# Opening with both means and the third product first, grams and substitution of the first token half inside W_in: one reordered decoder-layer kernel

### Which function is being tuned?

```
h = x + 0.5 * swiglu(rms_norm(x, norm_ffn1), w1, w3, w2)     # x: 1024 tokens x 1024 features, D_FF = 2816
n = rms_norm(h, norm_mix)
z = n @ w_in                                                 # 1792 RWKV columns, 1024 gMLP columns
y_rwkv = rwkv7_group(z[..., :RWKV_COLS], ...)                # shift, rates, decays, delta-rule recurrence, 8 heads x 64
y_sgu = chunked_sgu_group(z[..., RWKV_COLS:], ...)
h = h + concat(y_rwkv, y_sgu) @ w_out
h = h + 0.5 * swiglu(rms_norm(h, norm_ffn2), ...)
h = h + sigmoid(rms_norm(h, norm_ple) @ w_ple_gate) * (p @ w_ple)
out = rms_norm(h, norm_final)
```

### What does the change do?

Opening. TensorE does both means first, then the products of units 0 and 1 in the order 1, 2, 3, 5, 6, then 4 and 7 (before: mean, product 1 of unit 0, mean, then 1, 2, 5, 6, 7, 4, 3). Product 3 reads x itself, not a combination. Unit 1's weights are loaded between the two halves of x, and their sums, high and low parts are made before the inversion of the first mean. Half 1's squares go around the root of half 0. The reads and the parts of unit 2 are reordered to fit.

W_in. The key norms, their spreading, the cumulated decays and the scaled keys of the first token half come earlier, all four grams of that half and the load of its blocks come behind tile 8 of half 0, and the substitution's first steps run between the last tiles of half 1; the rest follows W_in.

```diff
     steps = win(0) + win(1, [("keep",)]) + [("tanh", 0), ("tanh", 1)]
-    steps += win(2, rates[0][:2] + both("ksq", 0), rates[0][2:]) + rates[1][:2] + both("kks", 0) + rates[1][2:]
-    steps += win(3, decays[:2] + both("ksq", 1), decays[2:half]) + both("kks", 1)
-    steps += win(4, both("ksq", 2)) + both("kks", 2) + both("ksq", 3)
-    steps += [("wsplit", 7), ("win", 5, 0), *both("kks", 3), ("knorm", 0), ("shift", 5, 0), ("knorm", 1), ("win", 5, 1), ("shift", 5, 1)]
+    steps += win(2, rates[0][:2] + both("ksq", 0), rates[0][2:]) + decays[:2] + both("kks", 0)
+    steps += win(3, both("ksq", 1)) + both("kks", 1)
+    steps += win(4, both("ksq", 2)) + both("kks", 2) + both("ksq", 3) + rates[1] + decays[2:half] + both("kks", 3)
     first, second = spread
-    steps += [("wsplit", 8), ("win", 6, 0), *first[0], *first[1], *first[2], ("win", 7, 0), ("shift", 6, 0), *first[3], cum[0],
-              ("shift", 7, 0), pbk[0], ("win", 8, 0), cum[1], pbk[1], ("shift", 8, 0), cum[2]]
-    steps += [("win", 6, 1), pbk[2], cum[3], grams[0], ("shift", 6, 1), *second[0], *second[1], pbk[3], decays[half], decays[half + 1],
-              ("win", 7, 1), grams[1], grams[2], *second[2], ("shift", 7, 1), decays[half + 2], decays[half + 3], *second[3],
-              grams[3], ("sub_load", 0), cum[half], ("win", 8, 1), ("shift", 8, 1), pbk[half], cum[half + 1], ("win_end",)]
-    steps += [turned[0], pbk[half + 1], cum[half + 2], gram[0], grams[half], pbk[half + 2], cum[half + 3], values[0],
-              grams[half + 1], pbk[half + 3], own_tiles[0], turned[1], grams[half + 2], gram[1], grams[half + 3], ("sub_load", 1)]
+    steps += [("wsplit", 7), ("knorm", 0), cum[0], ("win", 5, 0), ("knorm", 1), cum[1], ("shift", 5, 0), *first[0], *first[1],
+              ("win", 5, 1), *first[2], *first[3], ("shift", 5, 1), ("wsplit", 8), pbk[0], ("win", 6, 0), cum[2], pbk[1], ("shift", 6, 0),
+              ("win", 7, 0), cum[3], pbk[2], ("shift", 7, 0), pbk[3], ("win", 8, 0), grams[0], grams[1], grams[2], grams[3], ("sub_load", 0),
+              ("shift", 8, 0), *second[0], *second[1], decays[half], decays[half + 1], ("win", 6, 1), *second[2], *second[3], ("shift", 6, 1),
+              decays[half + 2], decays[half + 3], cum[half], ("win", 7, 1), pbk[half], cum[half + 1], ("shift", 7, 1), pbk[half + 1], cum[half + 2],
+              *sub[0][:2], ("win", 8, 1), ("shift", 8, 1), *sub[0][2:5], cum[half + 3], pbk[half + 2], ("win_end",)]
+    begin = [turned[0], gram[0], pbk[half + 3], grams[half], own_tiles[0], values[0], grams[half + 1], turned[1], gram[1], grams[half + 2],
+             grams[half + 3], ("sub_load", 1)]
+    steps += merge(begin, sub[0][5:13], 0.67)
     early = [p_turned[1], own_tiles[1], values[1]]
...
-    steps += merge(early, sub[0], 2.6)
+    steps += merge(early, sub[0][13:], 1.6)
...
-    UP_ORDER = [(v, p) for ps in ((1, 2), (5,), (6,), (7,), (4,), (3,)) for v in (0, 1) for p in ps]
+    UP_ORDER = [(v, p) for ps in ((1,), (2,), (3,), (5,), (6,), (4, 7)) for v in (0, 1) for p in ps]
...
-    READ_ORDER = [(v, op) for ops in (("u2", "c11", "u4"), ("u3", "c22"), ("c21",), ("c12",)) for v in (0, 1) for op in ops]
+    READ_ORDER = [(v, op) for ops in (("u2", "c11"), ("u4", "c12"), ("u3", "c22"), ("c21",)) for v in (0, 1) for op in ops]
...
                 sp.dma_start(*x_part(h, q)).then_inc(x_ready[h][q], 16)
-            for f in range(2):
-                load_up(1, f)
+                if h == 0:
+                    for f in range(2):
+                        load_up(1, f)
...
             pe.wait_ge(made, 8)
-            mean_squares(0)
-            up_product(*UP_ORDER[0])
-            mean_squares(1)
-            for v, p in UP_ORDER[1:]:
+            for h in range(HALVES):
+                mean_squares(h)
+            for v, p in UP_ORDER:
                 up_product(v, p)
...
                 square_x(0, q)
+            for piece in range(3):
+                high_up(1, piece)
+            for q in range(2):
+                square_x(1, q)
             root_x(0)
-            for q in range(X_PARTS):
+            for q in range(2, X_PARTS):
                 square_x(1, q)
             high_plain(1, 0, 0)
-            high_up(1, 0)
+            root_x(1)
             high_plain(2, HK, 0)
             copy_first(0)
-            high_up(1, 1)
-            high_up(1, 2)
-            root_x(1)
-            high_sum(5)
-            high_sum(6)
+            high_plain(3, HK, 1)
             copy_first(1)
-            high_sum(4)
-            high_sum(7)
-            high_plain(3, HK, 1)
+            for p in (5, 6, 4, 7):
+                high_sum(p)
...
             up_sums(0)
             for piece in range(3):
                 low_up(0, piece)
+            up_sums(1)
+            for piece in range(3):
+                low_up(1, piece)
             dve.wait_ge(vecs_ready, 16)
             invert_x(0)
-            for k in range(HK):
+            for k in range(HK + 2):
                 scale_x(0, k)
             low_plain(1, 0, 0)
+            for k in range(HK + 2, KD):
+                scale_x(0, k)
+            invert_x(1)
+            low_plain(2, HK, 0)
             for k in range(HK, KD):
-                scale_x(0, k)
-            up_sums(1)
-            low_plain(2, HK, 0)
-            low_up(1, 0)
-            invert_x(1)
-            for k in range(HK):
+                scale_x(1, k)
+            for k in range(2):
+                scale_x(1, k)
+            low_plain(3, HK, 1)
+            for k in range(2, HK):
                 scale_x(1, k)
             sum_x(5)
...
```

More of the change, by code:

```diff
@@ L248, in build @@
     X_SUM = {5: 1, 6: 2, 4: 3, 7: 4}
-    X_HIGH = {1: 1, 2: 2, 5: 3, 6: 4, 4: 5, 7: 6, 3: 7}
-    X_LOW = {1: 1, 2: 2, 5: 3, 6: 4, 7: 5, 4: 6, 3: 7}
+    X_SCALED = {1: HK, 2: KD, 3: KD + HK}
+    X_HIGH = {p: i + 1 for i, p in enumerate((1, 2, 3, 5, 6, 4, 7))}
+    X_LOW = {p: i + 1 for i, p in enumerate((1, 2, 3, 5, 6, 4, 7))}
+    HIDDEN_OF = [("c11", "c12", "c22", "c21")] + [HIDDEN] * (GROUPS - 1)
     MIX_ORDER = [(h, k) for k in range(KD) for h in range(HALVES)]
@@ L1611, in root_x, with high_plain @@
                 act.activation(x_rs[:, h, :], psum[:, 4 + h, :], ACT.Sqrt, bias=rms_eps[:]).then_inc(norm["rooted"], 1)
[L1613 to L1617, removed]
+            def high_plain(p, k, h):
+                act.wait_ge(x_in["scaled"], X_SCALED[p])
+                copy(b_high[p][:], xs[:, k:k + HK, half(h)], x_in["high"])
             def high_sum(p):
@@ L1646, in silu @@
             def silu(g, i):
-                act.wait_ge(ffn["read"], READ_AT[2 * g, HIDDEN[i]])
-                tile = silu_tile[HIDDEN[i][1:]]
+                act.wait_ge(ffn["read"], READ_AT[2 * g, HIDDEN_OF[g][i]])
+                tile = silu_tile[HIDDEN_OF[g][i][1:]]
                 act.activation(tile, tile, ACT.Silu).then_inc(ffn["silued"], 1)
@@ L2080, in low_plain @@
                 dve.wait_ge(x_in["high"], X_HIGH[p])
-                dve.wait_ge(x_in["scaled"], h * KD + k + HK)
+                dve.wait_ge(x_in["scaled"], X_SCALED[p])
                 dve.tensor_tensor(b_low[p][:], block(k, h), b_high[p][:].bitcast(F32), ALU.subtract).then_inc(x_in["low"], 1)
@@ L2088, in sum_x @@
                         4: (block(HK, 0), full[6])}[p]
-                dve.wait_ge(x_in["scaled"], KD + (HK if p == 5 else KD))
+                dve.wait_ge(x_in["scaled"], 2 * KD)
                 if p in (6, 4):
@@ L2147, in read_product @@
                     dve.wait_ge(ffn["read"], READ_AT[v, op])
-                    dve.wait_ge(ffn["silued"], 4 * g + HIDDEN.index(op) + 1)
+                    dve.wait_ge(ffn["silued"], 4 * g + HIDDEN_OF[g].index(op) + 1)
                     dve.tensor_tensor(tile_of(v, out), tile_of(v, out), silu_tile[out], ALU.mult).then_inc(ffn["hid"], 1)
@@ L2492, in _ @@
                 low_up(0, piece)
+            up_sums(1)
+            for piece in range(3):
+                low_up(1, piece)
             dve.wait_ge(vecs_ready, 16)
             invert_x(0)
-            for k in range(HK):
+            for k in range(HK + 2):
                 scale_x(0, k)
             low_plain(1, 0, 0)
+            for k in range(HK + 2, KD):
+                scale_x(0, k)
+            invert_x(1)
+            low_plain(2, HK, 0)
             for k in range(HK, KD):
-                scale_x(0, k)
-            up_sums(1)
-            low_plain(2, HK, 0)
-            low_up(1, 0)
-            invert_x(1)
-            for k in range(HK):
+                scale_x(1, k)
[3 more added lines that the diff above has]
+            for k in range(2, HK):
                 scale_x(1, k)
             sum_x(5)
-            for k in range(HK, KD):
-                scale_x(1, k)
-            low_up(1, 1)
             sum_x(6)
@@ L2513, in _ @@
             low_sum(6)
-            low_up(1, 2)
             sum_x(7)
+            low_sum(4)
+            read_product(0, "u2")
+            read_product(0, "c11")
             low_sum(7)
```

(13 more changed lines are left out.)

### Where does the old version spend its time?

How to read it: one execution, slowest core, us unless ns; L and a number is a source line. 1 busy time by engine, 2 the same in 40 slices (tenths; PEclk the granted TensorE clock), 3 DMA queues, 4 the chain that set the end, 5 groups by cost and what they waited for, 6 DMA issues and landing times.

```text
span 1178.1 us, 16143 instructions; the slowest of 8 cores (1167.8 to 1178.1 us)
## 1 busy us (share of the span) xinstructions
PE 1108.2 (94%) x6472; PEld 913.7 (78%) x6472; DVE 699.7 (59%) x969; ACT 418.6 (36%) x541; POOL 53.4 (5%) x64
## 2 busy tenths in 40 slices
PE   3678999999999999899999999999998999999996
PEld 1457888888888888688888888767777898888885
DVE  3797767676676655524323253625758855646876
ACT  4333223222322231222021143444463234356765
POOL 0000000000000000000000033000011201200000
PEclk9779999999999999899999999999998999898888
DMA  7003221321322222742141211110034633899760
GB/s 229 18 1 120 77 72 72 108 88 55 126 90 90 90 68 104 255 163 90 36 161 54 76 42 62 44 50 1 5 85 127 162 109 96 269 316 347 283 250 19
DMA packets 56030, 132.85 MB, mean 113 GB/s; under 512 B 29035, under 2 KB 31083, under 8 KB 50708
## 3 DMA queue, kind: packets, MB, share of 16 engines
q1 hardware_dynamic: 53296, 124.14, 31.8%
q10 hardware_dynamic: 2660, 7.67, 2.2%
HBM read 116.59 MB, written 15.20 MB: 112 GB/s over the span
## 4 chain that ended last, share of the span: by engine, by line
PE 87%; DVE 6%; DMA 2%; ACT 2%; issue 2%; SPq 0%; POOL 0%; DVEq 0%; ACTq 0%
PE psum L1063 22%; PE psum L1067 18%; PE psum L1068 18%; PE psum L1069 18%; PE psum L1058 3%; PE psum L1060 3%; PE psum L1059 3%; DMA xs<-in_xT 1%; DVE sub_t L2285 1%; DVE sub_x L2289 1%; DVE xs L2073 1%; DVE x_rs L2068 1%; PE psum L1199 1%; DMA x_low<-xl_scr 0%; DMA xl_scr<-sub_n 0%
## 5 line engine op out<-in xcount | busy, mean ns | idle before, releaser
L1067 PE MATMUL psum<-b_high,up_high 128*128 128x512 f32 x616 | 243.7, 396 | 23.8 <-DVE b_low L2082 11.4
L1068 PE MATMUL psum<-b_low,up_high 128*128 128x512 f32 x616 | 242.6, 394 | 0.0
L1069 PE MATMUL psum<-b_high,up_low 128*128 128x512 f32 x616 | 242.3, 393 | 0.0
L1067 PEld LDWEIGHTS psum<-b_high,up_high 128*128 128x128 f32 x616 | 117.5, 191 | 50.4 <-issue 22.2
L1067 PE MATMUL psum<-unit_high,down_high 128*128 128x512 f32 x352 | 137.9, 392 | 4.8 <-DVE down_low L2158 4.8
L1602 ACT ACTIVATE up_high<-up_full 128x1024 fp32r<-128x1024 f32 (+1 forms) x66 | 76.8, 1195 | 175.0 <-DVE up_full L2117 135.9
L1068 PE MATMUL psum<-unit_low,down_high 128*128 128x512 f32 x352 | 137.7, 391 | 0.0
L1069 PE MATMUL psum<-unit_high,down_low 128*128 128x512 f32 x352 | 137.7, 391 | 0.0
L1069 PEld LDWEIGHTS psum<-b_high,up_low 128*128 128x128 f32 x616 | 117.5, 191 | 24.7
L1068 PEld LDWEIGHTS psum<-b_low,up_high 128*128 128x128 f32 x616 | 117.6, 191 | 24.5 <-issue 0.2
L2123 DVE TENSOR_TENSOR up_low<-up_full,up_high 128x1024 fp32r<-128x1024 f32 (+1 forms) x66 | 90.4, 1398 | 4.6 <-ACT up_high L1602 2.5
(11 more groups left out here) (321 smaller groups left out, 1662.4 us busy)
## 6 DMA issues: line engine op xcount, KB each, us to landing
slot<-in_tail SPq DMA_DIRECT2D x17, 2048.0 KB, 10.9
up_full<-in_ffn_up SPq DMA_DIRECT2D x44, 512.0 KB, 3.5
unit_full<-hid_scr SPq DMA_DIRECT2D x11, 1024.0 KB, 5.8
hid_scr<-stage SPq DMA_DIRECT2D x10, 1024.0 KB, 4.0
down_full<-in_ffn_w SPq DMA_DIRECT2D x16, 512.0 KB, 3.6
raw<-in_w_in ACTq DMA_DIRECT2D x13, 512.0 KB, 4.1
raw<-in_w_in SPq DMA_DIRECT2D x9, 512.0 KB, 3.8
xs<-in_xT SPq DMA_DIRECT2D x8, 512.0 KB, 16.3
```

What stands on the lines that cost most here:

```text
L1067: pe.matmul(acc, weights_high, high, start=first, stop=False)
L1068: pe.matmul(acc, weights_high, low, start=False, stop=False)
L1069: return pe.matmul(acc, weights_low, high, start=False, stop=last)
```

### What were the times without the change?

| what | value |
|---|---|
| time, median of 3 runs (lowest, highest) | 1170.99 us (1167.36, 1216.12) |
| the profiled execution's own time, its span | 1179.92 us, 1178.1 us |
| busy: TensorE, VectorE, ScalarE, GpSimd | 94%, 59%, 36%, 5% of the span |
| the chain that ended last | TensorE 87%, VectorE 6%, DMA 2%, ScalarE 2% |
| opening: x squares of half 0 and of half 1 on ScalarE | end at 20.4 us; 26.39 to 30.3 us |
| opening: first up product starts, unit 2's first product starts | 37.13 us, 101.70 us |
| opening: VectorE, weight sums and low parts of unit 1 | 39.55 to 42.3, 44.54 to 45.8, 60.97 to 62.1, 70.91 to 72.6 us |
| full clock: from one 128x512 matmul to the next; twelve of them | 0.227 us; 2.7 us |
| W_in on TensorE | 729.8 to 867.5 us |
| first half's substitution, second half's (VectorE) | 885.6 to 914.1 us, 915.9 to 952.4 us |
| VectorE busy, 770 to 800 us; 880 to 950 us | 7.1 of 30 us; 58.6 of 70 us |

### What did the forecast say?

The prediction took TensorE, 94% busy, to bound the kernel, so gains come from its waits and slow-clock stretches: 1171 - 16 (opening) - 5 (behind W_in) = 1150 us, range 1139 to 1161.

### Faster or slower?

Faster: a run takes 0.98% less time than it did.

The changed kernel takes 0.9902 of the time of the kernel before (95% interval 0.9882 to 0.9922): about 11.5 us of 1171 us. Five executions of the changed kernel, at 1156.8 to 1161.2 us, stand beside six of the kernel before, at 1167.4 to 1172.0 us; over all twenty of each, the medians are 1178.4 and 1211.6 us. In some executions of every kernel the cores of one die run at a lower clock, so ratios leave out those executions, and stage times and core spans leave out those cores, as cores 4 and 5 in the profile of the changed kernel. All stage times are starts of TensorE's instructions.

What follows compares the result with a forecast made beforehand.

Steps and rivals of the forecast that it cites:

- 16 us from the opening: Opening: mean and unit 1's weight work into idle time, product 3 into the hole; about 86 us instead of 102.
- 5 us from the mixing stage: Behind W_in: up to 11 us removed by an earlier substitution, less likely new waits inside W_in; counted as 5 us.
- the new waits inside W_in: Inside W_in: new waits called likely, VectorE being nearly full from 880 to 950 us; no separate size given.
- the hole: Opening: TensorE's 9.4 us stand before product 5, for VectorE's low parts; product 3, needing no combination, goes there.
- first product at 37.6 us: Opening: with VectorE passes of 2.28 us laid out, the first product still starts near 37.6 us.
- unit 2 under way by 86 us: Opening: first product, fourteen products, slow clock and holes lead to about 86 us, where it was 102.
- 45.5 us had been summed: Opening: 38 us of products, 2.5 us slow clock, about 3 us of holes, a possible second slow stretch of 2 us.
- one hole of 2.5 us: Opening: 2.5 us allowed before unit 2's second product.
- up to 11 us off behind W_in: Behind W_in: 5.0 us idle, some 4 us of slow clock and over 2 us idle near 925 us, removable.
- start 20 us or more earlier: Behind W_in: starting the substitution 20 us or more earlier removes up to 11 us.
- the key norms with one tile of W_in to cover them: Inside W_in: key norms now have one tile of W_in to cover them, so new waits there are likely.

### Why the prediction of 1150 us was wrong

The forecast was 1150 us (1139 to 1161), 21 us or 1.8% faster: 16 us from the opening and 5 us from the mixing stage, with 0.57 on a change within 2%. Measured was 1.0% faster, about 11.5 us, with a median of 1158.1 us. The direction is right, the time lies inside the range near its upper end, and the forecast gain is nearly double the measured one. Two terms failed: the new waits inside W_in cost as much as the mixing order gave, and the opening gave 11 to 12 us instead of 16 us.

**The main cause.** The new opening gives the gain, and the new mixing order none that can be measured. With the opening alone the kernel took 0.9904 of the time before, with both parts 0.9902, each to within 0.2 or 0.3%, which would hide a gain of a microsecond or two. With the mixing order alone the mean span of a core was 1164.4 us, beside 1163.7 us for the kernel before on the same chip. W_in starts 11.8 us earlier on core 2 (719.4 instead of 731.2 us), and from there to the end of the mixing stage it takes as long as ever: 282.9 instead of 283.6 us, medians over six and eight cores.

**Opening, 16 us forecast, 11 to 12 us measured: the mechanism right, two terms too small.** The plan was: second mean and unit 1's weights into TensorE's and VectorE's idle time, product 3 into the hole, first product at 37.6 us, unit 2 under way by 86 us. VectorE, ScalarE and TensorE on core 2 of the changed kernel (start us, us, line, operation, idle before and what ended it):

```profile
21.52 0.69 DVE L2110 TENSOR_TENSOR up_full<-up_full 128x512 f32<-128x512 f32 x1 [3.59 <-DMA up_full<-in_ffn_up]
...
24.50 4.23 DVE L2124 TENSOR_TENSOR up_low<-up_full,up_high 128x1024 fp32r<-128x1024 f32 x3
29.51 3.35 DVE L2069 RECIPROCAL x_rs<-x_rs 128x512 f32<-128x512 f32 x1 [0.78 <-ACT x_rs L1614]
```

```profile
28.74 0.67 ACT L1614 ACTIVATE x_rs<-psum,rms_eps 128x512 f32<-128x512 f32 x1
```

```profile
40.05 0.76 PE L1071 MATMUL psum<-b_high,up_high 128*128 128x512 f32 x1 [3.28 <-DVE b_low L2083]
61.95 0.47 PE L1071 MATMUL psum<-b_high,up_high 128*128 128x512 f32 x1 [2.54 <-DVE b_low L2098]
86.93 0.50 PE L1071 MATMUL psum<-b_high,up_high 128*128 128x512 f32 x1 [1.19 <-DVE up_low L2124]
92.27 0.50 PE L1071 MATMUL psum<-b_high,up_high 128*128 128x512 f32 x1 [2.28 <-DVE up_low L2124]
```

- The fourteen products with the hole and the slow clock between them took what was laid out: from 40.05 us to 85.7 us, where TensorE ran dry (86.93 less 1.19), are 45.7 us, and 45.5 us had been summed.
- The first product came 2.5 us late, at 40.05 us. The weight work was not all in idle time. Unit 1's weights landed at 21.5 us, VectorE sat idle 3.6 us until then, and the sums and low parts ran to 28.7 us; the inversion of the first mean began at 29.51 us, 3.5 us later than the 25.98 us of before. Its last wait, 0.78 us, was for the root on ScalarE. That root started at 28.74 us, behind unit 1's high parts, which themselves waited for VectorE's sums, and two squares of half 1; in the kernel before it ran at 25.19 us. Both engines' new work stood in front of the first mean.
- At unit 2 TensorE waited twice, 1.2 us and 2.3 us, where one hole of 2.5 us had been allowed. So its second product started at 92.27 us; one product's 2.7 us less, that is 89.5 us where 86 us had been forecast. Of the 4 us or so that are missing, 2.5 us are the late first product and 1 us these waits; the rest is that core 2 of the kernel before reached unit 2 at 101.0 us and not at 102 us.
- VectorE's total work, more than its order, seems to set the opening. From 29.5 to 92.3 us VectorE is busy 58.5 of 62.8 us. With the first root moved ahead of the weight parts the first product came 3.4 us earlier, TensorE waited 4.0 us in front of product 3 instead, and W_in came only 1.9 us earlier. One other order was tried, so this is supported and not proven.

**Mixing stage, 5 us forecast, none measured: the failed step.** The forecast took up to 11 us off behind W_in and in effect set 6 us against it for new waits inside W_in. The first was about right: the stretch behind W_in got 9.6 us shorter (147.1 to 137.5 us), the wait of 5.0 us on the masked gram fell to 1.3 us, and the slow clock that followed it is gone. Some 1.8 us of it, on core 2, are TensorE work that moved into W_in (an estimate, from busy time times granted clock in the stretch: 132.6 and 130.8 us). The substitution, forecast to start 20 us or more earlier, started at 864.2 instead of 886.3 us on core 2, and 11.8 us of these 22 us are the opening's. Core 2 of the changed kernel, in the stretch where the kernel before had stood:

```profile
900.00:905.00 5.00, 5.00 (x54) 4.64 (x49) 3.93 (x7) 2.15 (x5) 2.30 (x2) 1.00 0.64 213
905.00:910.00 5.00, 3.74 (x34) 3.53 (x32) 4.93 (x8) 0.60 (x1) 4.76 (x7) 1.00 0.79 243
```

The second, the new waits inside W_in, is the term that was sized too small: W_in took 145.4 instead of 136.6 us. The place was named rightly, the key norms with one tile of W_in to cover them, and it alone cost more than was allowed for all. VectorE and ScalarE ahead of it, on core 2:

```profile
794.81 0.68 DVE L2229 TENSOR_SCALAR rn<-psum 40x512 f32<-40x512 f32 x1
...
800.45 3.33 DVE L2232 RECIPROCAL rn<-rn 40x512 f32<-40x512 f32 x1
804.48 0.68 DVE L2234 TENSOR_TENSOR rnL<-rn,rnH 40x512 fp32r<-40x512 f32 x1 [0.70 <-ACT rnH L1729]
```

```profile
793.65 1.28 ACT L1725 ACT_TABLE_LOAD   x1
...
795.52 0.63 ACT L1725 ACTIVATE rn<-rn 40x512 f32<-40x512 f32 x1 [0.58 <-DVE rn L2229]
```

From VectorE's reading of the norms' sums (`rn`, 794.8 us) to the end of `rnL` (805.2 us) it is 10.4 us, over the root on ScalarE, a reciprocal of 3.3 us on VectorE, a high part on ScalarE and the low part on VectorE; a product of W_in covers some 5.5 us of that. The root was done at 796.2 us, but the reciprocal started at 800.45 us: it stood in VectorE's list behind the reading of the W_in product that TensorE was still making. These 4.3 us are the order's, and nearly the size of the wait. ScalarE's table load before the root cost the chain nothing, since ScalarE then still waited 0.58 us for `rn`. TensorE waited 4.8 us, and then came the clock:

```profile
800.00:805.00 5.00, 0.50 (x5) 0.31 (x3) 4.27 (x4) 1.90 (x5) 0.00 (x0) 0.86 0.00 0
805.00:810.00 5.00, 4.69 (x10) 3.31 (x11) 4.22 (x8) 1.93 (x4) 0.00 (x0) 0.50 0.00 0
810.00:815.00 5.00, 5.00 (x22) 3.84 (x21) 1.08 (x3) 0.00 (x0) 0.00 (x0) 0.96 0.01 3
```

From 805 to 810 us the granted clock is 0.50, TensorE's lower level of 1.2 GHz, where the same window read 1.00 before. The Trainium skill, "TensorE: Matmul & The Clock Gate", Part 1 on the clock gate, puts it so: "the default state is throttled, and activity releases the throttle"; the trace agrees, with 1.00 up to the wait and 0.50 behind it. Of the 9.7 us that W_in takes longer on core 2, the wait is 4.8 us and the lower clock behind it 2.6 us; waits of 0.6 and 0.9 us more are part of the rest, and about 1.5 us are the TensorE work that moved in (busy time times granted clock inside W_in, 135.1 instead of 133.6 us). The kernel before paid much the same bill behind W_in, 5.0 us and a slow stretch: the change traded it for one 100 us further forward.

**Removing that wait cashed a part of the gain.** With the spreading of the norms one product later the wait was gone, but the four grams in a row then waited 2.3 us for their copies, the clock fell to 0.66 and 0.81 in the two windows behind it, and W_in was 3.5 us shorter, where 7 to 8 us had been expected. The mean span of a core was 1149.4 us, 4.8 us below the new opening alone on the same chip, so on the average core the mixing stage then gives about the 5 us of the forecast; no ratio exists for this kernel. With two grams pulled ahead as well, TensorE waited 1.0, 2.3 and 1.3 us for the scaled keys' decays and copies, and W_in was as long as in the changed kernel (144.9 us, ratio 0.9914). With the new opening, W_in's list as before and only the first substitution 5 to 7 us earlier, W_in took 136.4 us and the stretch behind it 143.1 us, 5 us less than with the opening alone, yet the ratio was 0.9915: in the profiled execution one DMA wait of 4.6 us and the slow clock behind it took the time back on the slowest core.

What stays open: how much a list without these waits would give, and whether the slowest core would keep it; the order that most suggests itself, the norms' reciprocal ahead of the reading of W_in's product on VectorE, was not run. Why the small DMAs land late on one core is open too. It is not the earlier order alone: with the opening alone one core waited 3.1 us for them as well.

### What carries over to other kernels?

When steps are moved forward to fill an idle stretch, price the place they go to as carefully as the one they leave: count the chain from the last operand to the first use over every engine (here 10 us for a root, a reciprocal and a split, 4 us of it waiting for its turn on VectorE) against what covers it (here 5.5 us of matmuls), and add to a wait of TensorE of 4 to 5 us the slow clock behind it, 2.5 to 4 us here behind the wait for `rnL`. Where two changes are put in one kernel, run each alone: the ratios 0.9904 and 0.9902 say at once which one pays. And where eight cores must all be done, look at the mean core and at the slowest one: with the first substitution earlier the mean core came 2 us below the opening alone, and the ratio did not move.

### What did the runs show of the hardware that was not expected?

- The same wait costs different cores different amounts. The wait for `rnL` was 4.8 us on cores 2 and 7 of the changed kernel, but core 7 (rows below) was at the lower clock from earlier on and for longer than core 2 (0.86, 0.50 and 0.96 in the same windows), and its W_in took 146.0 us instead of 144.7 us:

```profile
800.00:805.00 5.00, 1.25 (x3) 1.07 (x4) 3.60 (x4) 2.74 (x7) 0.00 (x0) 0.64 0.00 0
805.00:810.00 5.00, 5.00 (x12) 3.48 (x12) 3.97 (x6) 0.38 (x1) 0.00 (x0) 0.50 0.00 0
810.00:815.00 5.00, 5.00 (x19) 3.69 (x18) 0.73 (x3) 0.00 (x0) 0.00 (x0) 0.84 0.02 3
```

- A wait of only 2.3 us was followed by a slow stretch too (0.66 in its window with the norms later), while one of 1.3 us on the masked gram at 908 us in the changed kernel was not (1.00 throughout). The length of the wait does not settle it. With the norms later and two grams earlier, cores 2 and 5 of one execution had the same waits, 1.0, 2.3 and 1.3 us, and from 825 to 830 us these clocks, core 2 first; W_in took 148.5 and 141.7 us, in part because core 2's clock was low once more from 840 us on (0.83 to 850 us, then 0.81):

```profile
825.00:830.00 5.00, 4.74 (x23) 3.97 (x24) 3.06 (x9) 0.12 (x1) 2.65 (x2) 0.50 0.00 0
```

```profile
825.00:830.00 5.00, 5.00 (x22) 4.09 (x23) 1.57 (x5) 0.00 (x0) 1.69 (x2) 1.00 0.00 0
```

- The tail can run at a third clock. Core 7 of the kernel before, and the same core of the changed kernel:

```profile
1080.00:1140.00 60.00, 60.00 (x261) 51.23 (x260) 45.33 (x29) 39.94 (x31) 0.00 (x0) 0.81 0.81 289
```

```profile
1080.00:1140.00 60.00, 55.92 (x286) 46.10 (x285) 47.74 (x40) 41.29 (x44) 0.00 (x0) 1.00 0.65 228
```

TensorE is busy in both, at 0.81 in one execution and 1.00 in the other. The Trainium skill, "TensorE: Matmul & The Clock Gate", Part 1, describes a current limit once three cores of a die run dense matmuls, at 13/16 of the clock, 81.2%, held while the load lasts. The value agrees with the 0.81 here, though no run shows its cause; that it holds for all such load doesn't, as in the other execution all eight cores ran the same tail at 1.00 from 1020 to 1140 us, and the measurement decides.
